# Input tables of a state-space mixer formed by VectorE in whole quads instead of by GpSimd in half quads

## The diff under test

The code that forms E moves from GpSimd's loop to VectorE's. Its temporaries are now in VectorE's own scratch TV, so a quad goes in one pass of four operations over twice the columns (1,024 and 512) instead of two passes of four (512 and 256). VectorE forms the tables of quads 0 and 1 ahead of its loop, around the first readout tables, and those of quad q + 2 in iteration q, behind the readout tables of q + 1 and ahead of `skip`. On GpSimd the tables of quad q stood at the start of iteration q. The waits of the tables (for PT, BT and the buffer of E) go along.

```diff
--- before.py
+++ after.py
@@ -191,7 +191,6 @@
         E = p3("E", [128, 2, GQ, 2, 128])
         PT = p3("PT", [128, 2, 2, GQ, 128])
         BT = p3("BT", [128, 2, 2, GQ, 128])
-        TG = p3("TG", [128, 2, 2, GQ * 64])
         tb = p3("tb", [128, 2, GQ, 2, SH])
         BZ = p3("BZ", [128, 2, GQ, 2, 48])
         bq = p3("bq", [128, 4, GQ, 2, SH])
@@ -1329,8 +1328,25 @@
                 link(STT(f_im, t0, -1.0, t1, ALU.mult, ALU.subtract))
                 dve.sem_inc(sm("f_ready"), 1)
 
+            def input_tables(q):
+                s = q % 2
+                dve.wait_ge(sm(f"pt_loaded{s}"), 16 * (q // 2 + 1))
+                dve.wait_ge(sm(f"bt_loaded{s}"), 16 * (q // 2 + 1))
+                if q >= 2:
+                    dve.wait_ge(sm("s_done"), q - 1)
+                t0, t1 = (TV[:, i, 0:2 * GQ * 128].rearrange("p (ri n) -> p ri n", ri=2) for i in range(2))
+                bt, pt = (x[:, s, :, :, :].rearrange("p ri g n -> p ri (g n)") for x in (BT, PT))
+                TT(t0, bt, pt[:, 0:1, :].broadcast_to([128, 2, GQ * 128]), ALU.mult)
+                link(TT(t1, bt, pt[:, 1:2, :].broadcast_to([128, 2, GQ * 128]), ALU.mult))
+                tr = [t_.rearrange("p ri (g n) -> p ri g n", g=GQ) for t_ in (t0, t1)]
+                TT(E[:, s, :, 0, :], tr[0][:, 0, :, :], tr[1][:, 1, :, :], ALU.subtract)
+                link(TT(E[:, s, :, 1, :], tr[0][:, 1, :, :], tr[1][:, 0, :, :], ALU.add))
+                dve.sem_inc(sm("e_ready"), 1)
+
             dve.wait_ge(sm("w_used"), W_TILES - 1)
+            input_tables(0)
             readout_tables(0)
+            input_tables(1)
 
             dve.wait_ge(sm("w_used"), W_TILES)
 
@@ -1422,6 +1438,8 @@
                     scan(q // QB)
                 if q + 1 < NQ:
                     readout_tables(q + 1)
+                if q + 2 < NQ:
+                    input_tables(q + 2)
                 if q % QB == 2 and q > 2:
                     skip(q // QB - 1)
 
@@ -1546,22 +1564,6 @@
 
             for q in range(NQ):
                 s = q % 2
-                gp.wait_ge(sm(f"pt_loaded{s}"), 16 * (q // 2 + 1))
-                gp.wait_ge(sm(f"bt_loaded{s}"), 16 * (q // 2 + 1))
-                if q >= 2:
-                    gp.wait_ge(sm("s_done"), q - 1)
-                for h in range(2):
-                    gs = slice(2 * h, 2 * h + 2)
-                    t0, t1 = (TG[:, i, :, :] for i in range(2))
-                    bt, pt = (x[:, s, :, gs, :].rearrange("p ri g n -> p ri (g n)") for x in (BT, PT))
-                    TT(t0, bt, pt[:, 0:1, :].broadcast_to([128, 2, GQ * 64]), ALU.mult)
-                    link(TT(t1, bt, pt[:, 1:2, :].broadcast_to([128, 2, GQ * 64]), ALU.mult))
-                    tr = [t_.rearrange("p ri (g n) -> p ri g n", g=2) for t_ in (t0, t1)]
-                    TT(E[:, s, gs, 0, :], tr[0][:, 0, :, :], tr[1][:, 1, :, :], ALU.subtract)
-                    link(TT(E[:, s, gs, 1, :], tr[0][:, 1, :, :], tr[1][:, 0, :, :], ALU.add))
-                gp.sem_inc(sm("e_ready"), 1)
-
-
                 gp.wait_ge(sm(f"b_quad{q % 4}"), 16 * (q // 4 + 1))
                 if q >= 2:
                     gp.wait_ge(sm("strip_done"), q - 1)
```

## The computation

```python
SSM_GROUP_CH, SSM_GROUPS, SSM_STATE = 16, 64, 64     # 64 groups of 16 channels, 64 complex states each

def _s5_scan(u, lam_re, lam_im, log_dt, b_re, b_im, h0, reverse):
    ...
    a_bar = jnp.exp(lam * dt)
    b = lax.complex(b_re.astype(jnp.float32), b_im.astype(jnp.float32))
    b_bar = ((a_bar - 1.0) / lam)[..., None] * b
    ...
    bu = lax.complex(jnp.einsum('blgh,gnh->blgn', ug, b_bar.real),
                     jnp.einsum('blgh,gnh->blgn', ug, b_bar.imag))
    ...
    _, hs = lax.associative_scan(_linear_combine, (a, bu), reverse=reverse, axis=1)
    return hs

def _s5_readout(hs, c_re, c_im):
    y = (jnp.einsum('blgn,ghn->blgh', hs.real, c_re.astype(jnp.float32))
         - jnp.einsum('blgn,ghn->blgh', hs.imag, c_im.astype(jnp.float32)))
    ...
```

## Where the time went without the edit

| | us |
|---|---|
| median of 3 runs | 868.12 (867.17 to 869.59) |
| profiled execution, its own time | 862.32 |
| its span on the slowest core (8 cores: 844.4 to 860.5) | 860.5 |

### Its profile

The page is one execution under the profiler, slowest core; times in us unless marked ns, Lnnn a source line. Parts: engine busy times, 40 slices in busy tenths (PEclk is TensorE's granted clock), DMA queues, the critical chain, the costliest instruction groups (busy, mean ns, idle before and its releaser), DMA issues.

```text
span 860.5 us, 9955 instructions; the slowest of 8 cores (844.4 to 860.5 us)
## 1 busy us (share of the span) xinstructions
PE 645.3 (75%) x3752; PEld 432.4 (50%) x3752; DVE 503.2 (58%) x679; ACT 195.6 (23%) x357; POOL 327.7 (38%) x404
## 2 busy tenths in 40 slices
PE   2554586877678999999996374793698692998994
PEld 0110153444366888888873152562485392573441
DVE  6979995945041235345034779996989998400104
ACT  3660613732292011011100010021022121101011
POOL 1007529467100000000017979985899696000000
PEclk9985597888889999999997697786768786968997
DMA  8999887687524367877188977488647432946971
GB/s 231 319 227 269 275 258 231 199 222 218 143 51 121 132 164 222 225 199 215 31 197 203 231 231 227 104 220 188 168 141 205 120 93 65 350 123 201 326 271 49
DMA packets 87097, 164.84 MB, mean 192 GB/s; under 512 B 18693, under 2 KB 50693, under 8 KB 86665
## 3 DMA queue, kind: packets, MB, share of 16 engines
q1 hardware_dynamic: 56410, 134.78, 53.5%
q10 hardware_dynamic: 30240, 28.33, 13.4%
q0 software_dynamic: 400, 1.11, 0.3%
HBM read 150.48 MB, written 9.50 MB: 186 GB/s over the span
## 4 chain that ended last, share of the span: by engine, by line
PE 41%; DVE 22%; DMA 16%; POOL 6%; issue 5%; ACTq 5%; SPq 3%; ACT 3%; DVEq 0%; POOLq 0%
PE ps L483 6%; PE ps L484 6%; PE ps L485 6%; PE ps L648 5%; DMA x_in<-in_xT 3%; PE ps L637 3%; DMA w_pl<-in_w_pool 3%; DMA gate_w<-in_ada_gate 3%; ACTq L929 3%; POOL hz L1502 3%; DMA u_scr<-ust_first 2%; PE ps L608 2%; SPq L349 2%; DMA w<-in_w_z 2%; PE ps L743 2%
## 5 line engine op out<-in xcount | busy, mean ns | idle before, releaser
L483 PE MATMUL ps<-h,w_hi 128*128 128x512 f32 (+1 forms) x384 | 143.5, 374 | 4.5 <-issue 2.8
L484 PE MATMUL ps<-h,w_hi 128*128 128x512 f32 (+1 forms) x384 | 140.2, 365 | 0.0
L485 PE MATMUL ps<-h,w_lo 128*128 128x512 f32 (+1 forms) x384 | 138.6, 361 | 0.0
L483 PEld LDWEIGHTS ps<-h,w_hi 128*128 128x128 f32 x384 | 74.9, 195 | 29.3 <-issue 14.2
L662 PE MATMUL ps<-X,E 128*128 128x160 f32 x256 | 49.2, 359 | 51.7 <-POOLq L1562 30.2
L1526 POOL MEMSET BZ<- 128x768 f32 x1 | 0.7, 740 | 216.5 <-PE ps L485 216.5
L608 PE MATMUL ps<-w,h_own 128*128 128x512 f32 x128 | 72.4, 715 | 12.1 <-DMA w<-in_w_z 12.1
L484 PEld LDWEIGHTS ps<-h,w_hi 128*128 128x128 f32 x384 | 75.0, 195 | 10.9
L485 PEld LDWEIGHTS ps<-h,w_lo 128*128 128x128 f32 x384 | 74.2, 193 | 11.7
L662 PEld LDWEIGHTS ps<-X,E 128*128 128x128 f32 x256 | 46.6, 237 | 60.3 <-issue 60.2
L528 PE MATMUL ps<-ada_buf,cs 128*2 128x256 f32 x512 | 49.8, 494 | 34.5 <-DMA ada_buf<-in_ada_mod 28.8
(11 more groups left out here) (250 smaller groups left out, 1181.5 us busy)
## 6 DMA issues: line engine op xcount, KB each, us to landing
ada_buf<-in_ada_mod SPq DMA_DIRECT2D x64, 512.0 KB, 7.1
gate_w<-in_ada_gate SPq DMA_DIRECT2D x32, 512.0 KB, 5.3
w<-in_w_z SPq DMA_DIRECT2D x32, 512.0 KB, 10.3
w<-in_out_w SPq DMA_DIRECT2D x32, 512.0 KB, 11.5
x_in<-in_xT SPq DMA_DIRECT2D x8, 1280.0 KB, 18.5
w_raw<-in_w_ssm SPq DMA_DIRECT2D x32, 256.0 KB, 5.0
w_pl<-in_w_pool SPq DMA_DIRECT2D x32, 256.0 KB, 6.4
w<-in_glu_w SPq DMA_DIRECT2D x16, 512.0 KB, 5.9
```

The source lines that it names most:

```text
L483: pe.matmul(dst, wh, ah, start=start, stop=False, skip_group_check=True)
L484: pe.matmul(dst, wh, al, start=False, stop=False, skip_group_check=True)
L485: return pe.matmul(dst, wl, ah, start=False, stop=stop, skip_group_check=True)
```

## On the chip

The kernel now needs 1.4% more time.

The changed kernel took 880.5 us where the kernel before took 868.45 us beside it (medians). The ratio is 1.0135, 95% interval 1.0083 to 1.0188. A second comparison of the same two kernels, on another occasion, gave 1.0172 (1.0123 to 1.0222). It is slower, by 12 to 15 us.

A forecast was written before the change was run, and what follows sets the result against it. VectorE was taken to set the pace from third to sixteenth readout: busy 207.6 + 46 - 31 = 223 us, plus 10 us waits = 233 against 227.7, +5 us. Predicted 873 us, between 861 and 886; slower by over 0.3% 0.55.

The forecast's parts named there:

- 46 us of new work: Four added VectorE operations a quad, 3.8 us, for twelve quads' tables in the stretch from third to sixteenth readout: +46 us.
- 31 us given back as GpSimd falls idle: VectorE's operations in the stretch were to run faster without GpSimd's work beside them: -31 us of busy time.
- 1.8 us a quad: Estimated relief of VectorE's six operations of a quad, about half of them hit by GpSimd's work: 1.8 us a quad.
- for the scans it gave 9 us: Estimated relief of VectorE over the three scans in the stretch: some 9 us.
- 10 us of waiting in all: New VectorE waits for B table loads in two of four batches, and delayed own states: 10 us in the stretch.
- most of the present 20 us of idle time fills up: VectorE's existing idle time in the stretch, 20 us, was mostly to be filled.
- late own states would hold the scan: VectorE's load wait also delays skip and GELU, behind which ScalarE copies own states; inside the 10 us of new waits.
- the 5 that were forecast: Net loss in the stretch from third to sixteenth readout: 233 us against 227.7, so +5 us.
- The waits that were to go: The last states' wait of 11.9 us for GpSimd's late last table was to disappear.
- The strongest way to a faster kernel: Loads issued early enough, VectorE never waits, stretch 223 us or less, kernel 863 us; faster by over 0.3% had chance 0.28.

## Afterwards

### Why the prediction was right, and where its sum was off

**The main cause.** The kernel became 1.4 to 1.7% slower because VectorE, which takes its instructions in order, now waits itself for the loads of PT and BT, the factors of the input tables. From the first readout of the state sums (`slots`) on, it waits 7.0 us ahead of quad 3's table and 13.3 us in the stretch from the third readout to the sixteenth, means of the eight cores. GpSimd used to take these waits aside. With ScalarE issuing the same loads ahead of its tap copies, and all of VectorE's new work kept, these waits fell from 20 to 2.5 us and the kernel took 1.0032 times the time before (0.9990 to 1.0074): 9 to 12 us of the loss were gone. The waits alone, put into the kernel before with no work moved, cost 0.96% (0.66 to 1.26%).

**The work moved in cost little in the net, since VectorE ran faster for it.** The prediction said: 46 us of new work, 31 us given back as GpSimd falls idle. Both are there. The four operations of a table took 1,234, 1,226, 725 and 801 ns, 47.8 us for twelve quads. VectorE's busy time in the stretch rose only from 207.6 to 212.3 us on the slowest cores (206.4 to 212.1 in the mean of all), so 43 us were given back, 12 more than forecast. The two sides of this balance were measured each by itself. With early loads, taking the work out made the stretch 21 us shorter (227.9 to 207.0 us). With GpSimd kept busy on scratch data, the changed kernel's stretch grew by 23 us (236.4 to 259.6) and its time to 1.051 of the kernel before.

What is slowed goes by where the inputs lie, which the prediction did not use. The six operations that form a quad's readout tables, whose inputs both lie in SBUF, went from 6.4 to 4.8 us a quad. The product of PSUM with a table stayed at 1,357 ns and the reduction at 1,348 ns, whether GpSimd worked or not. The Trainium skill, SBUF — State Buffer, section "SBUF: two separate sides", says that VectorE and GpSimd share one pair of ports as an exclusive lock, and that VectorE's operations take it when they run in a two-port mode or have two SBUF inputs (these only against a GpSimd operation that reads SBUF). These traces agree on which operations are hit: those with two SBUF inputs changed (1,289 to 809 ns, for example), those with one did not (1,357 and 1,348 ns on both sides).

The 12 us too little did not come from the readout tables: for these the prediction gave 1.8 us a quad, from one slow and one quiet instance, and 1.6 us came, 20 us over 13 quads. It gave nothing for two small operations of `slots` with both inputs in SBUF, which gave back 7 us (from 485 and 482 to 209 and 196 ns). And for the scans it gave 9 us, where 16 us are left over for the scans and the rest; for example, the four small products at the head of a scan went from 779 to 399 ns each.

**The waits: right in kind, but more places and a wrong rest.** The prediction put 10 us of waiting in all into the stretch, for a load that it read as 14 us from its issue to its use (its rows, 575.0 and 589.9 us, make 14.9), in two of the four batches. In the stretch it came nearly only in these two, ahead of the tables of quads 8 and 12, with 7.4 and 5.5 us on the slowest core, 12.9 us together. What did not come out was the rest: VectorE was idle for 23.9 us in the stretch and not for 10. Some 11 us are short gaps between operations, 7.6 us of them there before as well; the longer waits of before, for TensorE and for the own states, did fill up. So "most of the present 20 us of idle time fills up" was the failed half of that step. It and the too small relief point opposite ways and nearly cancel, which is luck: 233 us were forecast for the stretch, 236.2 measured. The forecast that late own states would hold the scan also failed: that wait, 6.6 us on the slowest core before and 3.3 us in the mean, was 0.1 us after.

**What the sum left out.** It began at the third readout of the state sums and had no term for anything before it. VectorE's wait for quad 3's load falls just ahead of it (6.4 us on the slowest core, the load issued at 470.2 us and used at 489.6), and the part from the first to the third readout grew from 32.3 to 37.1 us. With the loads issued early it fell to 30.8 us. So these two parts lost 12 us and not the 5 that were forecast: 4.8 us there, 7.2 us in the stretch.

The first readout itself is held as well. VectorE forms the table of quad 1 ahead of it. In the kernel before, the first readout began 0.1 us after TensorE's last product for quad 0, on every core; in the changed kernel it began 7.9 to 10.2 us after it, as VectorE first waited some 4 us for quad 1's load and worked 4 us on its table. Against that, TensorE began quad 0's products 3 us sooner, as VectorE forms the first table in one pass of 4 us where GpSimd took 8. From the last product of the input projection to the first readout 12.4 us became 18.5 and 18.1 us (two profiles). The early loads do not touch this part (18.5 us), which may be why that kernel still ended at 1.0032 while its two later parts were together 2.8 us shorter than before. How much of these 6 us reaches the kernel's time is not shown, as the projection ahead ended at another time in each profile.

**The waits that were to go.** TensorE's last states had waited 11.9 us for a late GpSimd table. That is gone: the sixteenth readout of the state sums followed the fifteenth by 11.6 us instead of 18.8 (means of the cores). It is part of why the stretch did not grow by more.

**The other side.** The strongest way to a faster kernel was that the loads come early enough of themselves once GpSimd no longer holds the buffers, for 863 us. They did not: their issue hangs on ScalarE's place in its own order, behind up to sixteen tap copies, and not on the buffers: on the slowest core the buffers for quad 8 were free at 550.2 us, when quad 6's table was done, and its loads were issued at 567.0 us. Once they were moved by hand, the kernel came back to the time before, 0.3% above it, and not to 863 us: the stretch was 227.9 us and not under 223, since VectorE's busy 213 us and its short gaps remain.

**What stays open.** Of the 8 us that the waits alone cost in the kernel before, the parts from the first readout to the sixteenth show 4.5 in the one profile, that of an execution 4.5 us quicker than the median. Why a load of 512 KB takes 13 us and more until it can be used was not tested. The prediction put it down to the tap copies ahead of it on ScalarE's queue, but they can't be all of it: the loads of quads 0 and 1, issued by SyncE with no tap copy ahead, took 15.7 and 26.3 us to their use on the changed kernel's slowest core. No run formed quad 1's table behind the first readout, so the price of that place is not known by itself. No run had the loads early and GpSimd busy at once, so that the two effects add up is inferred from the runs with one of each.

### What to carry to other kernels

When work moves from a side engine to the one that sets the pace, move its waits in thought as well: an in-order engine pays for each wait at the place where it now stands, and a load that was early enough for the side engine's place in the order may be late for this one. Issue such loads sooner in the same change, and don't place the new work ahead of a result that is already there: here the first readout began 9 us later after its products for it. And price the work by what the two engines cost each other while both run, with the means over all instances of a line: here 48 us of new work on VectorE came with 43 us of relief.

### What the runs showed of the hardware that was not expected

- The slowdown of VectorE beside GpSimd is large in sum: 108 us more of GpSimd's elementwise work in the stretch made the same VectorE program busy for 36 us more (212.3 to 248.3 us). It spares the operations with an input in PSUM (1,357 and 1,356 ns, 687 and 687 ns with GpSimd idle and busy) and the one-input reduction (1,348 ns on both sides).
- One table of a quad cost GpSimd about 9.3 us of busy time (eight operations, 1,394 and 1,445 ns for 512 columns, 887 and 932 for 256, means of 520 to 800 us in the kernel before) and VectorE 4.0 us.
- The time from the issue of the BT load, always 512 KB, to the end of VectorE's or GpSimd's wait for it was 12.7 to 26.3 us in the rows shown, on ScalarE's queue (12.7 to 19.3) and on SyncE's (15.7 and 26.3). It can't be taken as a constant of the transfer's size.
